# Splitting each weight slab on GpSimd in pieces of 256 columns

### What does this kernel compute?

```python
z = h @ w_in                                   # input projection
y = jnp.concatenate([ya, yb], axis=-1) @ w_out # output projection
x = x + y
gate, val = jnp.split(rms_norm(x, w) @ w_up, 2, axis=-1)
y = (jax.nn.gelu(conv(gate)) * val) @ w_down
```

### Which lines change?

Both instructions of a slab's split become four each, over 256 columns. The semaphores are raised by the last piece only, and GpSimd waits once, between the high pieces and the low ones, as it did.

```diff
+PIECE = 256
...
-                pool.tensor_scalar(w_hi[:, k], w_raw[:, k % RAW], 1.0, 0.0, ALU.mult, ALU.add).then_inc(w_hi_done, 1)
+                for at_ in range(0, 1024, PIECE):
+                    part = slice(at_, at_ + PIECE)
+                    ins = pool.tensor_scalar(w_hi[:, k, part], w_raw[:, k % RAW, part], 1.0, 0.0, ALU.mult, ALU.add)
+                ins.then_inc(w_hi_done, 1)
                 pool.wait_ge(w_hi_done, s + 1)
-                pool.tensor_tensor(w_lo[:, k], w_raw[:, k % RAW], w_hi[:, k].bitcast(F32),
-                                   ALU.subtract).then_inc(w_ready, 1)
+                for at_ in range(0, 1024, PIECE):
+                    part = slice(at_, at_ + PIECE)
+                    ins = pool.tensor_tensor(w_lo[:, k, part], w_raw[:, k % RAW, part], w_hi[:, k, part].bitcast(F32),
+                                             ALU.subtract)
+                ins.then_inc(w_ready, 1)
```

### Where does the old version spend its time?

One profiled execution on the slowest core, in us unless ns is written; L12 is line 12 of the kernel. 1 busy time (PEld: TensorE's weight loads), 2 busy tenths in 40 slices (PEclk: granted clock), 3 DMA queues, 4 the chain that ended last, 5 costly groups with the idle time before them and its releaser, 6 DMA issues.

```text
span 1277.5 us, 24157 instructions
## 1 busy us (share of the span) xinstructions
PE 1223.4 (96%) x9325; PEld 1178.8 (92%) x9325; DVE 807.4 (63%) x1206; ACT 261.8 (20%) x514; POOL 699.6 (55%) x565
## 2 busy tenths in 40 slices
PE   6978899999999999999999998899999999999995
PEld 6967799999999999999999986799999999999995
DVE  6987577778787731126534688766777777762222
ACT  3015332111111200002111165422111111110002
POOL 6732257655665666665653441256665566566661
PEclk9989999999999999999999999999999999999998
DMA  5311123222222223223222310132222222222221
GB/s 212 116 58 34 32 71 100 82 82 96 85 82 86 94 83 100 99 94 115 84 83 67 102 50 33 34 110 85 97 82 82 89 92 82 83 98 93 90 81 71
DMA packets 35522, 108.88 MB, mean 85 GB/s; under 512 B 5984, under 2 KB 7792, under 8 KB 35472
## 3 DMA queue, kind: packets, MB, share of 16 engines
q1 hardware_dynamic: 29232, 102.51, 24.0%
q10 hardware_dynamic: 6240, 5.64, 1.4%
HBM read 103.00 MB, written 5.13 MB: 85 GB/s over the span
## 4 chain that ended last, share of the span: by engine, by line
PE 87%; DVE 9%; ACT 2%; issue 1%; DMA 0%; POOL 0%; ACTq 0%; POOLq 0%; SPq 0%; DVEq 0%
PE psum L424 21%; PE psum L426 20%; PE psum L425 20%; PE psum L437 6%; PE psum L435 4%; PE psum L436 4%; PE psum L438 4%; PE psum L439 3%; DVE even_winsum L1358 1%; PE psum L754 1%; PE psum L621 1%; DVE small L1579 1%; DVE even_rope_swapped L1340 1%; ACT diff_probs L1091 0%; DVE even_diff L1361 0%
## 5 line engine op out<-in xcount | busy, mean ns | idle before, releaser
L424 PE MATMUL psum<-h_hi,w_hi 128*128 128x272 f32 x2032 | 593.7, 292 | 14.4 <-DVE h_lo L1190 10.3
L426 PE MATMUL psum<-h_hi,w_lo 128*128 128x272 f32 x2032 | 588.8, 290 | 0.0
L425 PE MATMUL psum<-h_lo,w_hi 128*128 128x272 f32 x2032 | 585.8, 288 | 0.0
L395 POOL TENSOR_TENSOR w_lo<-w_raw,w_hi 128x1024 fp32r<-128x1024 f32 x187 | 465.1, 2487 | 15.6
L424 PEld LDWEIGHTS psum<-h_hi,w_hi 128*128 128x128 f32 x2032 | 383.2, 189 | 19.6 <-issue 16.7
L425 PEld LDWEIGHTS psum<-h_lo,w_hi 128*128 128x128 f32 x2032 | 383.9, 189 | 0.2
L426 PEld LDWEIGHTS psum<-h_hi,w_lo 128*128 128x128 f32 x2032 | 383.1, 189 | 0.0
L392 POOL TENSOR_TENSOR tick<-tick 1x1 f32<-1x1 f32 x183 | 38.5, 210 | 523.7 <-PE psum L426 444.4
L393 POOL TENSOR_SCALAR w_hi<-w_raw 128x1024 fp32r<-128x1024 f32 x187 | 197.5, 1056 | 9.3 <-DMA w_raw<-in_weights 8.0
L437 PE MATMUL psum<-y_both,w_hi 128*128 128x480 f32 x352 | 133.4, 379 | 0.0
L1290 DVE TENSOR_TENSOR x<-x,psum 128x240 f32 (+1 forms) x16 | 6.4, 401 | 176.1 <-PE psum L439 176.0
(11 more groups left out here) (217 smaller groups left out, 1456.1 us busy)
## 6 DMA issues: line engine op xcount, KB each, us to landing
w_raw<-in_weights SPq DMA_DIRECT2D x187, 512.0 KB, 3.5
x<-in_x SPq DMA_DIRECT2D x8, 272.0 KB, 5.6
out_y<-x SPq DMA_DIRECT2D x8, 272.0 KB, 2.4
out_diff_v_new<-odd_dv ACTq DMA_DIRECT2D x1, 1024.0 KB, 6.2
out_diff_k_new<-odd_kT ACTq DMA_DIRECT2D x1, 1024.0 KB, 4.7
even_rope<-in_rope ACTq DMA_DIRECT2D x1, 544.0 KB, 3.9
odd_rope<-in_rope ACTq DMA_DIRECT2D x1, 544.0 KB, 3.6
consts<-in_consts ACTq DMA_DIRECT2D x1, 384.5 KB, 4.7
```

What stands on the lines that cost most here:

```text
L395: pool.tensor_tensor(w_lo[:, k], w_raw[:, k % RAW], w_hi[:, k].bitcast(F32), ALU.subtract).then_inc(w_ready, 1)
L424: pe.matmul(out, wh, xh[:, cols], start=first and n == 0, stop=False)
L425: pe.matmul(out, wh, xl[:, cols], start=False, stop=False)
L426: ins = pe.matmul(out, wl, xh[:, cols], start=False, stop=last and n == len(pairs) - 1)
```

### How fast was the old version?

| | before |
|---|---|
| time, median of 3 runs | 1279.79 us (1279.7 to 1280.58) |
| profiled execution, its own time | 1279.63 us |
| its span | 1277.5 us |
| TensorE busy | 1223.4 us (96%) |
| VectorE busy | 807.4 us (63%) |
| GpSimd busy | 699.6 us (55%), 565 instructions |
| `w_hi` instruction (L393) | 187 of 1056 ns mean |
| `w_lo` instruction (L395) | 187 of 2487 ns mean |
| chain that ended last | PE 87%, DVE 9%, ACT 2%, issue 1% |

### What happened to the run time?

Change in run time: -0.22%.

| | before | after |
|---|---|---|
| time, median of 14 runs | 1280.61 us (1279.7 to 1282.5) | 1278.17 us (1277.07 to 1281.21) |
| ratio | | 0.9978, 95% interval 0.997 to 0.9986 |
| profiled execution: time, span | 1279.63, 1277.5 us | 1277.45, 1275.7 us |
| VectorE busy | 807.4 us | 676.8 us |
| GpSimd busy | 699.6 us | 990.4 us |

The account below looks back on a forecast made before the run. TensorE was taken as the bound, busy 96% of the span, so only its waits could shrink. The terms summed as 1279.8 - 6 - 2 + 0.5 = 1272.3 us; the forecast was 1272.5 us, between 1267 and 1282.

Parts of the forecast that it names:

- VectorE gets in between pieces: In GpSimd's split, VectorE was to start between pieces, cutting its longest blocked stretch from 2.4 us to 0.6 to 0.7.
- The rival of the prediction: Back-to-back pieces don't let VectorE in; each blocked stretch grows about 0.4 us, time about 1282 us; chance of slower 0.14.
- Six more instructions cost a slab 0.9 us, and that stays hidden: On GpSimd, six instructions of 0.15 us add some 0.9 us to 3.5, hidden since a slab lasts over 6 on TensorE.
- The start gives back half a microsecond: At the kernel's start the first slab is ready later, which was to cost 0.5 us.
- no matmul waits for a slab: GpSimd's split was taken to be off the path, as the ring of slabs is four deep.
- Half of 20 blocked us goes, so layer 0 gains 6: From 30 to 90 us, halving VectorE's 20 blocked us was to remove about 6 of TensorE's 7.5 idle us.
- Layer 1 gives an estimated 2 us: In layer 1's linear and differential attention, where VectorE is less blocked, 2 us were to be gained.
- The FFNs give nothing: In the FFNs, where TensorE is already full, no gain was expected.

### Why was the prediction wrong?

The forecast was 1272.5 us, a gain of 7.3 us: 6 in layer 0, 2 in layer 1, less half a microsecond at the start (these terms alone give 1272.3). Measured were 1278.17 us against 1280.61, a gain of 2.4 us. The direction held, and so did the mechanism by which VectorE waits less, but all three terms had the wrong size: in the traces the start gave back 3.2 us, layer 0 gained 0.2 and layer 1 gained 4.9. That the sum still came out as a gain is in part luck, since a term that was too large and one that was too small offset each other.

**The main cause of the outcome** is VectorE's shorter waits behind GpSimd in the differential attention of layer 1, less a later start. With pieces for the 36 slabs around layer 1's mixer alone, the kernel took 1275.3 us (ratio 0.9954, interval 0.9941 to 0.9967), and the operation that subtracts the two probability tiles fell from 17.9 to 10.9 us over 18 instructions; before, one of them over 128 columns took 2.51 us beside a `w_lo` instruction, where the next such one, with GpSimd idle, took 0.35. With whole slabs at the start and pieces elsewhere it took 1275.82 us, so the pieces of the first four slabs give back over 2 us. TensorE's clock is not the cause: two kernels with whole slabs in layer 1 ran its differential attention at a mean granted clock of 1.00 and took 84.3 us for it, the kernel before 84.4 at 0.98, and three kernels with pieces there 80.7. Over all of layer 1 those two took 673.5 us and the three 668.9 to 669.0.

**VectorE gets in between pieces: right.** A semaphore wait between two GpSimd instructions is not needed. The convolution's first product fell from a mean of 2366 to 845 ns. The wait that became shorter is the blocking which the Trainium skill describes in "SBUF — State Buffer", section "Who interferes with whom": who issues first has the shared ports for its whole instruction, and the other fully blocks. By that rule, smaller GpSimd instructions mean shorter waits for VectorE, and the traces agree with these 2366 and 845 ns. The rival of the prediction, that back-to-back pieces shut VectorE out and the time is about 1282 us, fell.

**"Six more instructions cost a slab 0.9 us, and that stays hidden": right behind the start.** Undisturbed, a slab's pieces take 1.51 and 2.81 us in place of 1.04 and 2.39, together 0.9 us, and after the first two slabs no matmul of the changed kernel waited for one. What was left out is that GpSimd also waits at each new boundary: the mean piece of `w_lo` took 898 ns where an undisturbed one takes 0.70 us (2.81 over four).

**"The start gives back half a microsecond": this step failed.** It gave back 3.2 us. The first product needs slab 0 at once, so there GpSimd's split is close to the path. That "no matmul waits for a slab" was so before the change, but slab 0 was ready at 8.88 us and the first matmul began at 9.60, which leaves 0.7 us. In pieces, `h_lo` operations got in and slab 0 was ready 2.6 us later (11.48 in place of 8.88 us); for slab 1, VectorE's addition of 2176 columns, 2.94 us long, held GpSimd between two pieces, and it was ready 5.3 us later. TensorE then waited 13.0 us for `w_lo`, where it had waited 10.3 for `h_lo`. With pieces for the first four slabs alone, the kernel took 1286.24 us against 1280.8 of the kernel before run beside it, ratio 1.0036 (1.0024 to 1.0048).

**"Half of 20 blocked us goes, so layer 0 gains 6": this step failed, and it was the largest.** Layer 0 gained 0.2 us. With pieces for its mixer alone the ratio was 0.9999 (0.9991 to 1.0008). Two things were wrong in it. First, it took only what long-blocked operations would save and charged nothing to operations that had run free. With GpSimd at work nearly all the time (50.2 of 58.4 us, 34.3 of 58.8 before), most of VectorE's operations from SBUF to SBUF meet a piece: the windows' sums gained 4.0 us, but three kinds of short or free operations lost 3.4 us; one over 16 columns went from 176 to 608 ns. In all, VectorE's busy time fell by 3.3 us (56.7 to 53.4) where ten were forecast. Second, it let a microsecond saved anywhere in the stage count against TensorE's idle time. All that VectorE saved lay in the first 30 us (busy 25.35 us before, 22.32 after), where TensorE is busy for 30.00 of 30.00 us in both, and went into waiting for TensorE's next chunk, 2.53 us at once at 47 us. In the 36 us behind them, where TensorE waits, VectorE was busy 34.35 us before and 34.43 after.

**"Layer 1 gives an estimated 2 us": this term was mis-sized.** It gave 4.9 us. There GpSimd works in bursts, with pauses of 4 to 19 us before and 3 to 17 after (busy 22 of 80 us before, 30 of 76 after), so the free operations stay mostly free, while the waits of 2.5 us behind a whole `w_lo`, which stood between score and probability on a chain that TensorE waits for, are cut.

**The FFNs give nothing: right.** VectorE's busy time fell by 106 us in the two long FFN stretches (264.9 to 213.7 and 228.2 to 173.4 us), and layer 1 took the same 669 us with and without pieces in its FFN. TensorE is full there: before and after it is busy 433.99 of 435 us in the first of the two stretches and 380.00 of 380 in the second.

**What is left of layer 0** is 1 to 2 us that come with TensorE's clock. The layer took 564.0 to 564.2 us in three kernels (the one before, the changed one, and that with pieces for layer 1's mixer alone). It took 565.2 with whole slabs at the start and pieces elsewhere, 565.4 with pieces for layer 0's mixer alone, and 566.3 with pieces at the start only. TensorE was busy 547.1 to 547.5 us in the first three and 548.5 to 548.9 in the others, for the same matmuls, and idle 16.5 to 16.9 us in all but the last, which has 17.4. So in these traces pieces in layer 0 neither shorten nor lengthen TensorE's waits there by more than 0.4 us. The three longer ones have one more stretch of four microseconds at a mean granted clock of 0.65 to 0.72, near 76 us or near 80; the others are at 1.00 there. It does not go by the pieces: with pieces in layer 0's mixer two kernels have the stretch and one has not, with whole slabs one has it and two have not. Why the clock fell in some and not in others stays open, and no run holds it fixed.

### What carries over to other kernels?

In this kernel, cutting an instruction that blocks another engine paid where the blocked engine was on the path and the blocking one worked in bursts; where the blocking one worked almost without pause, long waits turned into many short ones. Two stages of one kernel show this, and no run varies the pauses alone. Count only what is saved in the part of a stage where the engine that limits it is idle. Price both sides: the operations that ran free before, and the cut engine's own waits at each new boundary. Before calling an engine off the path, look at the start, where no ring is filled yet, and at how much time is left there (0.7 us here), and apply the cut only to the stage that gains (here 36 of 187 slabs, 1275.3 us in place of 1278.2, the same within the noise as 1275.8 with 183 slabs in pieces).

### What did the runs show of the hardware that was not expected?

At the boundaries of GpSimd's instructions VectorE gets in even without a wait between them, and GpSimd then waits in turn, which the prediction had not counted: the first `w_lo` grew from 2.35 to 4.22 us and the second from 2.76 to 6.86, while `h_lo` and the additions ran in between. VectorE's copies of two columns also wait: of the three that follow one another in the FFN, one went from 448 to 272 ns and the next from 155 to 408. Cutting 1024 columns into four costs 0.47 us for the scaling and 0.42 us for the subtraction, some 0.15 us for each instruction added. TensorE's granted clock can differ between kernels whose layer 0 has the same matmuls and the same idle time: from 74 to 78 us it was 0.65 with pieces for layer 0's mixer alone and 1.00 in the kernel before.
